# Experts placed by token count: sixty-four slots and two products for twelve of thirty-two

### What does this kernel compute?

```python
logits = (hf @ w_router + b_router)                 # hf: 512 x 1024
top_vals, top_idx = lax.top_k(logits, 4)            # 4 of 32 experts for each token
gates = jax.nn.softmax(top_vals, axis=-1)
...
    def expert_block(args):                         # the tokens of one expert, e
        tok, g, e = args
        xb = h_pad[tok]
        gu = xb @ w_gu[e] + b_gu[e]                 # 1024 -> 2048
        glu = jnp.minimum(gu[:, :D_EXPERT], SWIGLU_LIMIT)
        lin = jnp.clip(gu[:, D_EXPERT:], -SWIGLU_LIMIT, SWIGLU_LIMIT)
        act = glu * jax.nn.sigmoid(SWIGLU_ALPHA * glu) * (lin + 1.0)
        return (act @ w_down[e] + b_down[e]) * g[:, None]   # 1024 -> 1024
...
out = jax.ops.segment_sum(ys.reshape(m, d), slot_tok, num_segments=n + 1)[:n]
```

### What does the change do?

Experts 0 and 1 keep the first two places in the walk. The other 30 are ordered on the chip by their number of tokens, and twelve places (3, 5, 8, 10, 13, 15, ... 28, 30) take the twelve with the fewest. Such a narrow place has 64 slots. Its transposed rows lie in one tile of 128 columns, the high parts in columns 0 to 63 and the low parts in 64 to 127, so that two products (this tile with the weights' high part and with their low part) take the place of three. The result's lower 64 rows then hold what belongs to the low parts: ScalarE copies them out of PSUM, and TensorE adds them to the upper 64 (and the upper to the lower) by a product with a shifted identity, `fold`. This is done once after the gate and up products (4 products) and once after the down products (2). The order, and the ranks and gates in the new order, are computed during the first expert by VectorE and by a product with a permutation (`place_experts`, `permute`, `placed`). SyncE reads the expert's number from SBUF into a register before it issues the loads for that place. The slot tables of narrow places compare with an index that ends at 63; a narrow expert with over 64 tokens would be taken up by a further walk.

```diff
+FIXED = 2
+NARROW = sorted([5 * a + 3 for a in range(6)] + [5 * a + 5 for a in range(6)])
+WIDE = E - len(NARROW)
+HALFP = P // 2
...
+        def high_of(tile, j, b):
+            return tile[:, 0, 4 * b:4 * b + 4, 0:HALFP] if narrow(j) else tile[:, 0, 4 * b:4 * b + 4, :]
+
+        def low_of(tile, j, b):
+            return tile[:, 0, 4 * b:4 * b + 4, HALFP:P] if narrow(j) else tile[:, 1, 4 * b:4 * b + 4, :]
...
             def stream(r):                                     # SyncE
+                ids_at = {}
                 for e, c in chunks():
+                    if c == 0 and e >= FIXED:
+                        if is0(r) and e == FIXED:
+                            sp.wait_ge(ids_ok, 1)
+                        ids_at[e] = sp.value_load(ids[0:1, e:e + 1], min_val=0, max_val=E - 1)
                     if not is0(r) or chunk_no(e, c) >= RAW:
-                        load_chunk(sp, r, e, c)
+                        load_chunk(sp, r, e, c, ids_at.get(e))
...
+            def gu_low_half(r, e):                             # ScalarE
+                act.wait_ge(chunk_used, done(r, e, NG - 1))
+                act.wait_ge(act_ok, E * r + e)
+                act.activation(fold_gu[HALFP:P, :].rearrange("p (a n) -> p a n", a=4), ps[HALFP:P, GU:GU + 4, :],
+                               ACT.Copy).then_inc(gu_low, 1)
+
+            def y_low_half(r, e):
+                act.wait_ge(chunk_used, done(r, e, NCH - 1))
+                act.wait_ge(scattered, 16 * (T + E * r + e))
+                act.activation(fold_y[HALFP:P, :].rearrange("p (a n) -> p a n", a=2), ps[HALFP:P, DN:DN + 2, :],
+                               ACT.Copy).then_inc(y_low, 1)
...
             def sigmoid(r, e):
-                act.wait_ge(chunk_used, done(r, e, NG - 1))
-                after(act, act_ok, E * r + e)
+                if narrow(e):
+                    act.wait_ge(gu_folded, narrow_no(r, e) + 1)
+                else:
+                    act.wait_ge(chunk_used, done(r, e, NG - 1))
+                    after(act, act_ok, E * r + e)
...
                 for i in range(1, E):                          # act_round
                     for c in range(LEAD if i == 1 else 0, NG):
                         split_hi(act, r, i, c)
+                        if c == 1 and i >= 2 and narrow(i - 2):
+                            y_low_half(r, i - 2)
                         if c == 3 and i >= 2:
                             y_rows(r, i - 2)
...
-                    sigmoid(r, i)
+                    if narrow(i):
+                        gu_low_half(r, i)
+                    else:
+                        sigmoid(r, i)
                     if i + 1 < E:
                         turn_x_hi(r, i + 1)
                     split_hi(act, r, i - 1, NCH - 1)
+                    if narrow(i):
+                        sigmoid(r, i)
                 split_hi(act, r, E - 1, NG)
                 split_hi(act, r, E - 1, NG + 1)
                 turn_a_hi(r, E - 1)
                 split_hi(act, r, E - 1, NG + 2)
+                y_low_half(r, E - 2)
+                split_hi(act, r, E - 1, NG + 3)
                 y_rows(r, E - 2)
-                split_hi(act, r, E - 1, NG + 3)
                 y_rows(r, E - 1)
...
                 if is0(r):                                     # dve_round, first expert
-                    most_rows()
-                    spread_gates()
+                    read_counts()
+                    first_gates()
                     split_lo(dve, 0, 0, 0)
                 turn_x_lo(r, 0)
                 for c in range(1 if is0(r) else 0, NG):
                     split_lo(dve, r, 0, c)
-                    if c == 1:
+                    if is0(r) and c == 1:
+                        spread_gates()
+                    if c == 2:
                         slot_gates(r, 0)
                         slot_gates(r, 1)
+                    if is0(r) and c == 2:
+                        place_experts()
+                    if is0(r) and c == 3:
+                        turn_g_lo()
                     if is0(r) and c == 4:
-                        turn_g_lo()
+                        placed()
...
-                    lin(r, i)                                  # dve_round, every expert
+                    if not narrow(i):
+                        lin(r, i)
                     if i + 1 < E:
                         turn_x_lo(r, i + 1)
+                    if narrow(i):
+                        split_lo(dve, r, i - 1, NCH - 1)
+                        lin(r, i)
                     activate(r, i)
-                    split_lo(dve, r, i - 1, NCH - 1)
+                    if not narrow(i):
+                        split_lo(dve, r, i - 1, NCH - 1)
...
+                parts = ((0, 0), (0, 1)) if narrow(e) else ((0, 0), (0, 1), (1, 0))   # TensorE, chunk_products
                 for j in range(nj):
-                    for n, (x_, b) in enumerate(((0, 0), (0, 1), (1, 0))):
+                    for n, (x_, b) in enumerate(parts):
                         for q, bank in enumerate(banks):
                             ins = pe.matmul(bank, a[x_][j], w[:, b, j, 512 * q:512 * q + 512],
...
+            def fold_gate_up(r, e):
+                pe.wait_ge(gu_low, narrow_no(r, e) + 1)
+                for q in range(4):
+                    ins = pe.matmul(ps[:, GU + q, :], fold[HALFP:P, :], fold_gu[HALFP:P, 512 * q:512 * q + 512],
+                                    start=False, stop=True, skip_group_check=True)
+                ins.then_inc(gu_folded, 1)
+
+            def fold_down(r, e):
+                pe.wait_ge(y_low, narrow_no(r, e) + 1)
+                for q in range(2):
+                    ins = pe.matmul(ps[:, DN + q, :], fold[HALFP:P, :], fold_y[HALFP:P, 512 * q:512 * q + 512],
+                                    start=False, stop=True, skip_group_check=True)
+                ins.then_inc(y_folded, 1)
...
+                    if c == 2 and i >= 2 and narrow(i - 2):    # gate_up
+                        fold_down(r, i - 2)
...
+                    if c == NG and e + 1 < E and narrow(e + 1):    # down
+                        fold_gate_up(r, e + 1)
+                    if c == NG and e == E - 1:
+                        fold_down(r, E - 2)
```

More of the change, by code:

```diff
@@ L278, with narrow @@
 SIG_TOP = 1.0 / (1.0 + math.exp(-ALPHA * LIMIT))
-DENSE_AT = [(0, 3), (0, NG), (1, 1), (1, 5)]
+DENSE_AT = [(0, 5), (0, NG), (1, 2), (1, 5)]
 ROUNDS = SEQ // P
+FIXED = 2
+NARROW = sorted([5 * a + 3 for a in range(6)] + [5 * a + 5 for a in range(6)])
+WIDE = E - len(NARROW)
+HALFP = P // 2
+NOWHERE = 1.0e4
+def narrow(j):
+    return j in NARROW
 def build(nc, x, positions, g_attn, w_in, g_qa, g_ka, g_idx_k, lambda_q1, lambda_k1,
@@ L364, in build @@
         rank = place("rank", [P, T, E + 1], F32, offset=o_qb + 63488)
-        sel_gu = place("sel_gu", [P, P], F32R, offset=o_qb + 64800)
-        gdup = place("gdup", [P, T, 2, E], F32, offset=o_qb + 49152)
-        gT = place("gT", [2 * E, 2, T * P], F32R, offset=o_qb + 12288)
+        sel_gu = place("sel_gu", [P, P], F32R, offset=o_qb + 64032)
+        gdup = place("gdup", [P, T, 3, E], F32, offset=o_qb + 64544)
+        gT = place("gT", [3 * E, 2, T * P], F32R, offset=o_qb + 12288)
+        fold_gu = place("fold_gu", [P, 2048], F32R, offset=o_qb + 32768)
+        fold_y = place("fold_y", [P, D], F32R, offset=o_qb + 50176)
+        spread = place("spread", [P, 2 * E], F32R, offset=o_qb + 49152)
+        ids = place("ids", [P, E], I32, offset=o_qb + 49408)
+        ordered = place("ordered", [P, E], F32, offset=o_qb + 49536)
+        tie = place("tie", [P, E], F32, offset=o_qb + 49664)
+        crow = place("crow", [P, E], F32, offset=o_qb + 49792)
+        key = place("key", [P, E], F32, offset=o_qb + 49920)
+        held = place("held", [P, E], F32, offset=o_qb + 50048)
+        one2 = place("one2", [P, T * TOPE, FIXED], F32, offset=o_qb + 84992)
+        gden2 = place("gden2", [P, T, FIXED], F32, offset=o_qb + 85120)
+        kcol = place("kcol", [P, 8], F32, offset=o_qb + 85152)
+        left = place("left", [P, P], BF16, offset=o_qb + 85184)
         at["free"] = kept
@@ L394, in build @@
         rstd = place("rstd", [P, 5, 8], F32)
-        rp = place("rp", [P, 2, 8, ROT], F32)
+        rp = place("rp", [P, 2, 8, ROT], F32, offset=at["free"])
+        iota_n = place("iota_n", [P, P], F32, offset=at["free"])
+        fold = place("fold", [P, P], F32R, offset=at["free"] + 512)
+        at["free"] += 1024
         xroot = place("xroot", [P, T], F32)
@@ L497, in build @@
         counted = sem("counted")
+        counts_read = sem("counts_read")
+        tables_ok = sem("tables_ok")
+        fold_ok = sem("fold_ok")
+        spread_ok = sem("spread_ok")
+        permuted_ps = sem("permuted_ps")
+        ids_ok = sem("ids_ok")
+        rank_ok = sem("rank_ok")
+        tokg_ok = sem("tokg_ok")
+        gu_low = sem("gu_low")
+        gu_folded = sem("gu_folded")
+        y_low = sem("y_low")
+        y_folded = sem("y_folded")
```

(140 more changed lines are left out.)

64 lines of the change are left out of this document (38 added, 26 removed).

### What did one profiled run look like?

How to read it: one execution, slowest core, us unless ns; L and a number is a source line. 1 busy time by engine, 2 the same in 40 slices (tenths; PEclk the granted TensorE clock), 3 DMA queues, 4 the chain that set the end, 5 groups by cost and what they waited for, 6 DMA issues and landing times.

```text
span 1508.6 us, 18823 instructions
## 1 busy us (share of the span) xinstructions
PE 1454.6 (96%) x7148; PEld 1197.1 (79%) x7148; DVE 1310.3 (87%) x1320; ACT 1105.7 (73%) x1197; POOL 232.7 (15%) x120
## 2 busy tenths in 40 slices
PE   6999888999999999999999999999999999999996
PEld 5887767776788888888888888888888888888885
DVE  5799777558899999989999999999999999899995
ACT  5676654456778778887877788787787878887773
POOL 1122000011111121111111121111111211111101
PEclk9999979999999999999999999999999999999999
DMA  5422011178999999999999999999999999999991
GB/s 147 152 58 69 29 56 42 49 280 322 328 370 372 369 368 366 374 368 373 366 370 370 370 372 370 376 364 357 369 368 368 368 364 373 369 368 362 381 359 36
DMA packets 102307, 448.53 MB, mean 297 GB/s; under 512 B 18496, under 2 KB 23616, under 8 KB 69376
## 3 DMA queue, kind: packets, MB, share of 16 engines
q1 hardware_dynamic: 89808, 428.32, 73.4%
q0 software_dynamic: 9792, 18.90, 5.2%
q10 hardware_dynamic: 2608, 0.01, 0.1%
HBM read 440.89 MB, written 23.07 MB: 308 GB/s over the span
## 4 chain that ended last, share of the span: by engine, by line
PE 86%; DVE 9%; ACT 2%; issue 2%; DMA 1%; POOL 0%; POOLq 0%; ACTq 0%; DVEq 0%
PE ps L1948 68%; PE ps L1710 2%; PE ps L1712 2%; PE ps L1711 2%; PE ps L1958 2%; PE ps L1917 2%; PE ps L1722 2%; PE ps L1909 2%; DVE work L1388 1%; DVE nmax L1399 1%; PE ps L1813 1%; DVE top L1387 1%; DVE W L571 1%; DMA out_dram<-ysb 1%; PE ps L1784 0%
## 5 line engine op out<-in xcount | busy, mean ns | idle before, releaser
L776 DVE TENSOR_TENSOR whl<-wraw,whl 128x2048 fp32r<-128x2048 f32 x384 | 865.7, 2288 | 83.4 <-ACT whl L771 74.7
L771 ACT ACTIVATE whl<-wraw 128x2048 fp32r<-128x2048 f32 x384 | 732.8, 1919 | 206.5 <-PE ps L1948 206.5
L1948 PE MATMUL ps<-whl,xT 128*128 128x512 f32 x3120 | 730.6, 392 | 1.3 <-issue 1.3
L1948 PEld LDWEIGHTS ps<-whl,xT 128*128 128x128 f32 x3120 | 580.6, 188 | 122.8 <-issue 2.0
L1948 PE MATMUL ps<-whl,aT 128*128 128x512 f32 x1488 | 346.1, 391 | 0.6 <-DVE whl L776 0.6
L1948 PEld LDWEIGHTS ps<-whl,aT 128*128 128x128 f32 x1488 | 276.9, 188 | 57.0 <-DVE whl L776 1.0
L941 POOL DMA_INDIRECT out_dram<-ysb,idx x32 | 100.6, 3144 | 453.3 <-ACT ysb L1222 453.3
L932 POOL DMA_INDIRECT xg<-h_rows,idx x32 | 88.3, 2759 | 471.2 <-DVE idx L1606 463.6
L1710 PE MATMUL ps<-W,HT 128*128 128x512 f32 (+1 forms) x184 | 73.1, 397 | 5.8 <-DVE W L571 4.8
L1712 PE MATMUL ps<-W,HT 128*128 128x512 f32 (+1 forms) x184 | 70.1, 381 | 0.0
L1711 PE MATMUL ps<-W,HT 128*128 128x512 f32 (+1 forms) x184 | 69.8, 379 | 0.0
(11 more groups left out here) (246 smaller groups left out, 1377.0 us busy)
## 6 DMA issues: line engine op xcount, KB each, us to landing
wraw<-in_w_gu_dram SPq DMA_DIRECT2D x256, 1024.0 KB, 8.1
wraw<-in_w_down_dram SPq DMA_DIRECT2D x128, 1024.0 KB, 7.1
WR<-in_w_in_dram SPq DMA_DIRECT2D x20, 512.0 KB, 3.6
WR<-in_w_o_dram SPq DMA_DIRECT2D x8, 512.0 KB, 3.7
xs<-in_x_dram SPq DMA_DIRECT2D x4, 512.0 KB, 7.9
WR<-in_x_dram SPq DMA_DIRECT2D x4, 512.0 KB, 3.6
out_dram<-WR SPq DMA_DIRECT2D x4, 512.0 KB, 2.6
h_rows<-WR SPq DMA_DIRECT2D x4, 512.0 KB, 2.6
```

The lines of the kernel that those rows point to most:

```text
L771: act.activation(whl[:, n % HL, 0, :], wraw[n % RAW], ACT.Copy).then_inc(chunk_hi, 1)
L776: eng.tensor_tensor(whl[:, n % HL, 1, :], wraw[n % RAW], whl[:, n % HL, 0, :].bitcast(F32), ALU.subtract).then_inc(chunk_lo, 1)
L1948: ins = pe.matmul(bank, a[x_][j], w[:, b, j, 512 * q:512 * q + 512], start=c == NG and j == 0 and n == 0, stop=last and j == nj - 1 and n ...
```

### How long did it take before?

| | |
|---|---|
| median of 3 runs | 1509.83 us (1509.43 to 1511.98) |
| span of the profiled execution | 1508.6 us |
| TensorE (PE) busy | 1454.6 us, 96% |
| VectorE (DVE) busy | 1310.3 us, 87% |
| ScalarE (ACT) busy | 1105.7 us, 73% |
| GpSimd (POOL) busy | 232.7 us, 15% |
| DMA moved | 448.53 MB, mean 297 GB/s |
| products of weight chunks (L1948), share of the chain that ended last | 68% |

### What happened to the run time?

Slower: a run takes 3.8% more time than it did.

The changed kernel took 1568.49 us (median, 1566.14 to 1570.63) against 1510.15 us in the same comparison, a ratio of 1.038 (95% interval 1.0367 to 1.0393): 58 us slower where 28 us faster was forecast.

The account below looks back on a forecast made before the run. TensorE, busy 100%, was taken to set the pace, with VectorE's splitting and the transfers limiting the gain to 34.5 us an expert; 1509.8 - 31 (two products) + 3 (ordering and end) = 1482 us, range 1466 to 1502 us.

Parts of the forecast that it names:

- what two products give: Expert walks: two products in narrow places take 1.0 us off each of some 31 experts, 31 us.
- 383 GB/s: Weight transfers: the rate if never idle, from 368 GB/s at 0.96 busy; 13.1 MB an expert then takes 34.1 us.
- TensorE's saving of 9.8 us a narrow expert: Narrow expert on TensorE: 48 of 144 products dropped, 6 folding ones gained, 9.8 us less; not all can be had.
- the two limits: VectorE's splitting and the weight transfers: each allows an average of 34.1 us an expert; 34.5 us was taken.
- the price of the folds: Narrow experts: folds counted as 6 added products, within the 9.8 us net saving on TensorE.
- the stall in the queues: ScalarE's and VectorE's in-order queues: folds stall splitting, narrow expert 36.5 us, 12 us in all, 1525 us; slower chance 0.08.
- the ordering: First expert: ordering work partly replaces gate work done ahead of it; with the kernel's end +3 us.
- the end of the kernel: Last narrow expert: rows written later, final rows wait for that scatter (11.5 us); with the ordering +3 us.

### Why was the prediction wrong?

**Main cause.** The change made the kernel 58 us slower because two steps of a narrow expert's down result stand too early in ScalarE's fixed queue. Behind the split of chunk 3 ScalarE waits, for up to 7.0 us, for a folding product that TensorE issues only behind its own chunk 2; all later splits stand behind that wait, VectorE's splits behind ScalarE's (120.5 us of waiting in 900 us, 58.4 us before), and TensorE, with four buffers of split weights, runs dry. Walks (the time from the start of one expert to that of the next) two places behind a narrow expert took 40 to 42 us instead of 35.6 us. From 500 to 1400 us TensorE stood idle 78.1 us, not at all before, and its granted clock fell from 1.00 to 0.96; the two had about equal shares in what the steps cost, as worked out below. With these two steps moved later, and no other change, the kernel took 1510.96 us: 57.5 of the 58.3 us came back. Moving only the later of the two, the copy of the rows behind the folding product, brought 47.8 us.

**Right: what two products give.** The forecast took 1.0 us off each of 31 walks, 31 us, since VectorE's splitting and the transfers were each reckoned to allow some 34.1 us a walk, 34.5 us with a margin, whatever TensorE saves. With two products and the folds left out, 36.1 us were gained over the same kernel with all places wide (1484.84 against 1520.92 us), at 34.2 us a walk, with VectorE busy 95% and the transfers 0.99 at 386 GB/s; 383 GB/s had been worked out. So it was read rightly that most of TensorE's saving of 9.8 us a narrow expert cannot be had. Which of the two limits holds is less sure. In that kernel all but 1 of TensorE's 58.9 us of idle time, from 500 to 1400 us, ended with VectorE, and no engine waited for a transfer. VectorE and its queue are therefore what the profile shows to hold TensorE up; that the transfers set the pace is not shown, though their sum came to the same 34.1 us.

**Wrong: the price of the folds.** This is the step that failed. The sum counted the folds as six products, 1.4 us of TensorE per narrow expert, and took the stall in the queues as an outside chance of 0.08, at 12 us in all. Measured, both folds cost 83.7 us, 7.0 us per narrow expert: 57.5 us by the place of the two steps, 17.3 us by the gate fold and 8.8 us by what remains of the down fold. The mechanism had been named; it was not worked out. It could have been, from the diff and the rows: ScalarE may split a chunk as soon as TensorE is done with the one four chunks earlier, so it reaches the copy of the rows soon after TensorE begins the expert (4.8 us after, in place 7). The product it waits for comes three chunks later, 3 x 2.7 us, and only one of the four split chunks is then left, 2.7 us, against 1.1 + 1.9 + 2.3 us that the copy and the two halves of the next split take. This estimate makes TensorE stand 2.6 us for each narrow expert, 31 us in all, and turns 1482 us into 1513 us. It is about the standing that the two steps cost. The other half of their price, the same products at a lower clock, no row of the kernel before could show, as its clock was 1.00 there.

The Trainium skill, in "TensorE: Matmul & The Clock Gate", section "Architectural detail: the array is 16× 32×32, not 1× 128×128", calls ScalarE's and VectorE's queues strict FIFO. The trace agrees: in place 7 the split of chunk 4 began at 616.38 us, right behind the rows' copy of 615.37 us that had stood 7.03 us.

**Wrong: the ordering.** It was put at some 3 us together with the end of the kernel. With ordering and register addresses alone the kernel took 10.8 us more than before, all of it in the first expert (40.5 us instead of 29.4 us). VectorE does 9.1 us of work between splits there, 6.1 us of ordering and 3.0 us of gate work that had stood ahead of the walk, at a time when nothing is split ahead: TensorE waits 6.0 us for splits (0 before) and 3.7 us for the activation (2.0 before). That the place of this work is the trouble, and not its amount, is how the timeline reads; a kernel with the work elsewhere was not tried. Fetching by an address in a register cost nothing that shows: all walks from place 2 on stayed at 35.6 us.

So the terms, from differences of measured times: -36.1 (two products) + 10.8 (order) + 83.7 (folds) = +58.4 us. They add up to the whole by the way they are taken; the forecast had -31 and +3, and nothing for the folds beyond their products.

**The clock's share.** In the changed kernel TensorE's granted clock fell, to 0.96 of the 2.4 GHz on average from 500 to 1400 us, 0.98 with the two steps late and 1.00 before. It fell after waits: the transposes behind a wait of 2.5 us took 1.97 us where the same eight took 1.04 us elsewhere, in a stretch (477.5 to 482.5 us) that had 0.69.

```profile
411.54 1.04 PE L2105 MATMUL ps<-ident,xg 128*128 128x128 f32 x8
...
479.54 1.97 PE L2105 MATMUL ps<-ident,xg 128*128 128x128 f32 x8 [2.50 <-DVE gslot L1795]
```

From place 3 to the start of place 30, 27 walks, TensorE ran the same 4073 instructions in the changed kernel and in the one with the two steps late (first and second line; start and end, length, busy time of TensorE, its weight loads, VectorE, ScalarE and GpSimd, then granted clock, share and GB/s of the transfers):

```profile
458.97:1467.25 1008.28, 921.75 (x4073) 729.07 (x4072) 876.25 (x567) 783.95 (x668) 127.40 (x54) 0.96 0.93 351
463.33:1415.00 951.67, 893.51 (x4073) 712.61 (x4072) 877.31 (x567) 787.77 (x669) 135.92 (x54) 0.98 0.97 372
```

Of the 56.6 us between them, 28.4 us are TensorE standing idle longer (86.5 against 58.2 us), and 28.2 us are the same instructions taking longer. The two levels of the clock are 2.4 and 1.2 GHz. Over the whole executions its means were 0.956 of 1565.9 us and 0.972 of 1510.3 us; if TensorE had work all the time at the lower level, that took 68.9 and 42.3 us from it, by this estimate 27 us of difference, nearly all of the second half. Both halves came back with the two steps. That the clock fell because TensorE stood still is the likely reading and not shown by itself: a run that keeps the clock and leaves the stalls was not tried.

### What carries over to other kernels?

Before adding a step that makes an engine wait for another, write down where that engine stands in the pipeline when it reaches the step: a helper that runs four buffers ahead of TensorE gives that lead away if it waits there for something TensorE does only now. Put such a step where its input has been made when the engine comes to it; here two and three chunks later were enough for 57.5 us. And when work is taken from the busiest engine, look at the next ones (here 93% and 96% busy) for what can be gained, and at the queues for what the new order can lose.

### What did the runs show that was not expected?

A wait on a helper engine has no fixed price: 40.7 us of ScalarE's standing over the run cost about 10 us of the kernel, 57.6 us at the other step 48 us. By the timeline the first came while chunks were still split ahead, the second after that lead was spent. And a stop of TensorE cost more than its length: beside 28.4 us of added standing, the same instructions took 28.2 us longer, with the granted clock down to 0.96. The transfers also carried more than in the kernel before once they were asked to: 386 GB/s at 0.99 busy, in the kernel without folds, against 369 GB/s at 0.96.
